# Two fixed experts in the first turn of each layer, with their weights loaded behind the mixer's output product

### What is the reference?

```python
def moe_ffn(t, router_w, router_b, w_gate, w_up, w_down, sh_gate, sh_up, sh_down):
    scores = jax.nn.sigmoid((t @ router_w).astype(jnp.float32))
    sel = scores + router_b.astype(jnp.float32)
...
    _, top_idx = lax.top_k(masked, TOP_K)
    top_w = jnp.take_along_axis(scores, top_idx, axis=-1)
    top_w = top_w / jnp.sum(top_w, axis=-1, keepdims=True) * ROUTED_SCALE
...
    shared = (jax.nn.silu(t @ sh_gate) * (t @ sh_up)) @ sh_down
    def body(acc, blk):
        e, tok, w = blk
        xb = t[tok]
        hid = jax.nn.silu(xb @ w_gate[e]) * (xb @ w_up[e])
        yb = (hid @ w_down[e]) * w[:, None].astype(t.dtype)
        return acc.at[tok].add(yb), None
```

### Which lines change?

The first two quarters of a layer's first turn go to experts 0 and 1, whatever the routing says. Their ranks are forced to 0 and 1 by a count for ranking of 16384 and 16383, and their six loads are issued in `mix_end`, behind the last output product and the stores of `v`. The third quarter's expert is the one with the most tokens of the rest; its loads are issued within the routing, as soon as the list of experts is written. The fourth keeps its place behind `s_sd`. The plan of the first turn changes with that: in layer 0 the fixed experts have one block each and the third expert two, in layer 1 the fixed experts share one block. The third quarter's buffer is now allocated before the routing, not behind it. The number of blocks of the first turn stays five and three.

```diff
--- before.py
+++ after.py
@@ -64,6 +64,7 @@
 
 
 
+
     def __init__(self, first, turn, stride):
         self.first, self.turn, self.stride = first, turn, stride
         self.entries = len(turn) * 2 // stride
@@ -77,7 +78,7 @@
             halves = [q for b in blocks for q in b]
             at = len(rank_h)
             if i < self.turns:
-                ranks = [0, 1, NE - 2, NE - 1] if i == 0 else [2 + (self.turns - 1) * q + i - 1 for q in range(UNROLL)]
+                ranks = list(range(UNROLL)) if i == 0 else [UNROLL + (self.turns - 1) * q + i - 1 for q in range(UNROLL)]
                 for q in range(UNROLL):
                     self.place[ranks[q]] = 64 * (at + halves.index(q)) + 1
                     self.room[ranks[q]] = 64 * halves.count(q)
@@ -96,8 +97,9 @@
 
 
 CONST = {}
-PLANS = (Plan([(0, 0), (0, 0), (1, 1), (1, 1), (2, 3)], [(0, 0), (1, 1), (2, 3)], 2),
-         Plan([(0, 0), (1, 1), (2, 3)], [(0, 1), (2, 3)], 1))
+PLANS = (Plan([(0, 0), (1, 1), (2, 2), (2, 2), (3, 3)], [(0, 0), (1, 1), (2, 3)], 2),
+         Plan([(0, 1), (2, 2), (3, 3)], [(0, 1), (2, 3)], 1))
+FIXED = 2
 
 
 def const_table():
@@ -117,6 +119,7 @@
         "group_rows": (i[:, None] % 32) == np.arange(2)[None, :],
         "eps": np.full((P, 1), EPS),
         "one": np.ones((P, 1)),
+        "fixed": np.where(i < FIXED, 16384 - i, 0)[:, None],
     }
     for dim in (ROPE, GD):
         half = dim // 2
@@ -494,6 +497,12 @@
 
                     for i in range(n):
                         store_v(i)
+                    sp.wait_ge(s_out, 2 * n)
+                    ring = self.ring[:].rearrange("p a n -> p (a n)")
+                    for q in range(FIXED):
+                        quarter = ring[:, q * 3 * KC * FF:(q + 1) * 3 * KC * FF]
+                        self.expert_gate_up(sp, layer, slice(q, q + 1), q, quarter)
+                        self.expert_down(sp, layer, slice(q, q + 1), q, quarter)
                     sp.wait_ge(s_rt, 64)
                     sp.wait_ge(s_v, 16 * n)
 
@@ -1234,6 +1243,8 @@
             self.w8 = self.sb(st, "weight8", [P, NT, TOPK])
             with ExitStack() as s0:
                 self.last_quarter = self.sb(s0, "ring_last", [P, 3 * words])
+                self.s_gu = [self.sem(s0, f"gate_up_loaded{j}") for j in range(UNROLL)]
+                self.s_dn = [self.sem(s0, f"down_loaded{j}") for j in range(UNROLL)]
                 self.s_shared = self.sem(s0, "shared_loaded")
                 shared = [self.last_quarter[:, i * words:(i + 1) * words] for i in range(2)], self.last_quarter[:, 2 * words:]
                 plan = PLANS[layer]
@@ -1244,6 +1255,9 @@
                 with ExitStack() as s1:
                     v = self.sb(s1, "v", [P, n, D])
                     self.mix_end(layer, mixed, w_out, v, vT, router, tables, shared)
+                ring = self.ring[:].rearrange("p a n -> p (a n)")
+                more = self.sb(s0, "ring_more", [P, 3 * words])
+                self.quarters = [ring[:, 0:3 * words], ring[:, 3 * words:], more[:], self.last_quarter[:]]
                 self.shared_hidden = self.sb(s0, "shared_hidden", [P, n, FF])
                 self.key = self.sb(s0, "slot_of_expert", [P, NT, NE])
                 self.weight = self.sb(s0, "weight_of_expert", [P, NT, NE])
@@ -1253,6 +1267,15 @@
                 plan = self.plan_projection(n) if carry else None
                 self.expert_turns(layer, n, vT, f, plan["at"]["dv"] + 1 if carry else 0)
             self.ffn_end(layer, n, f, plan, self.outputs(carry) if carry else None)
+
+    def expert_gate_up(self, sp, layer, e, q, quarter):
+        words, a = KC * FF, self.a
+        sp.dma_start(quarter[:, 0:words], a["exp_w_gate"][layer, e].rearrange("e (p c) n -> p (e c n)", c=KC)).then_inc(self.s_gu[q], 16)
+        sp.dma_start(quarter[:, words:2 * words], a["exp_w_up"][layer, e].rearrange("e (p c) n -> p (e c n)", c=KC)).then_inc(self.s_gu[q], 16)
+
+    def expert_down(self, sp, layer, e, q, quarter):
+        words = KC * FF
+        sp.dma_start(quarter[:, 2 * words:], self.a["exp_w_down"][layer, e].rearrange("e (p c) n -> p (e c n)", c=2)).then_inc(self.s_dn[q], 16)
 
     def route(self, layer, n, router, vT):
 
@@ -1275,6 +1298,7 @@
             plan = PLANS[layer]
             listed = plan.halves + plan.loads
             count = self.sb(st, "count", [NE, 1])
+            ranked = self.sb(st, "count_for_rank", [NE, 1])
             diagonal = self.sb(st, "count_diagonal", [NE, NE])
             above = self.sb(st, "has_more", [NE, NE])
             equal = self.sb(st, "has_equal", [NE, NE])
@@ -1295,10 +1319,19 @@
                 "exp_done", "dve_chain", "chosen_ready", "ranks", "diagonal_ready", "counts_wide",
                 "extra_ready", "extra_before", "listing_ready", "block_experts", "columns_ready", "columns_wide"))
             s_et, s_turned, s_chT, s_pl, s_place = (self.sem(st, x) for x in ("exp_turned", "chosen_turned", "chosen_T_ready", "places_counted", "places_ready"))
-            s_sg, s_ss = self.sem(st, "shared_gate_up"), self.sem(st, "shared_silu")
+            s_sg, s_ss, s_listed = self.sem(st, "shared_gate_up"), self.sem(st, "shared_silu"), self.sem(st, "experts_listed")
             LB, EB, RB, CB, XB, WB, SB = 6, 5, 0, 1, 2, 7, 3
             shared = self.last_quarter[:, 0:2 * KC * FF].rearrange("p (s c n) -> p c s n", s=2, c=KC)
             with nc.Block() as block:
+                @block.sync
+                def _(sp):
+                    sp.wait_ge(s_listed, 1)
+                    for q in range(FIXED, UNROLL - 1):
+                        n_load = plan.halves + q
+                        e = sp.value_load(self.block_expert[0:1, n_load:n_load + 1], min_val=0, max_val=NE - 1)
+                        self.expert_gate_up(sp, layer, bass.ds(e, 1), q, self.quarters[q])
+                        self.expert_down(sp, layer, bass.ds(e, 1), q, self.quarters[q])
+
                 @block.tensor
                 def _(pe):
                     pe.wait_ge(s_e, 1)
@@ -1408,13 +1441,14 @@
 
                     shared_hidden(0)
                     dve.wait_ge(s_rank, 1)
-                    chain(dve.tensor_copy(count[:], ps[0:NE, CB, 0:1]))
-                    dve.tensor_scalar(diagonal[:], self.k("ident")[0:NE, 0:NE], count[:], None, ALU.mult).then_inc(s_dg, 1)
+                    dve.tensor_copy(count[:], ps[0:NE, CB, 0:1])
+                    chain(dve.tensor_tensor(ranked[:], ps[0:NE, CB, 0:1], self.k("fixed")[0:NE, :], ALU.max))
+                    dve.tensor_scalar(diagonal[:], self.k("ident")[0:NE, 0:NE], ranked[:], None, ALU.mult).then_inc(s_dg, 1)
                     dve.wait_ge(s_cnt, 1)
 
                     counts = ps[0:NE, CB, 64:64 + NE]
-                    dve.tensor_scalar(above[:], counts, count[:], None, ALU.is_gt)
-                    chain(dve.scalar_tensor_tensor(equal[:], counts, count[:], self.k("tri_gt")[0:NE, 0:NE], ALU.is_equal, ALU.mult))
+                    dve.tensor_scalar(above[:], counts, ranked[:], None, ALU.is_gt)
+                    chain(dve.scalar_tensor_tensor(equal[:], counts, ranked[:], self.k("tri_gt")[0:NE, 0:NE], ALU.is_equal, ALU.mult))
                     chain(dve.tensor_tensor(above[:], above[:], equal[:], ALU.add))
                     chain(dve.tensor_reduce(rank[:], above[:], AX, ALU.add))
                     for i in range(2):
@@ -1445,7 +1479,7 @@
                     chain(dve.tensor_reduce(total[:, 1:2], one[:, 0:plan.more], AX, ALU.add))
                     chain(dve.tensor_scalar(self.turns[:], total[:, 1:2], float(plan.turns - 2), None, ALU.add))
                     dve.wait_ge(s_bx, 1)
-                    chain(dve.tensor_copy(self.block_expert[:], ps[0:1, XB, 0:listed]))
+                    dve.tensor_copy(self.block_expert[:], ps[0:1, XB, 0:listed]).then_inc(s_listed, 1)
 
                     dve.wait_ge(s_bc, 1)
                     key = self.key[:, 0:n, :]
@@ -1476,9 +1510,7 @@
         MOST = LEAD + B * (plan.turns + plan.more)
         words = KC * FF
         with ExitStack() as st:
-            more = self.sb(st, "ring_more", [P, 3 * words])
-            ring = self.ring[:].rearrange("p a n -> p (a n)")
-            quarter = [ring[:, 0:3 * words], ring[:, 3 * words:], more[:], self.last_quarter[:]]
+            quarter = self.quarters
             sh_T = self.sb(st, "shared_hidden_T", [P, 2, 2, P])
             s_end = self.sem(st, "pool_ended")
             s_sg, s_ss, s_sh, s_st_, s_sT, s_sd, s_sf = (self.sem(st, q) for q in (
@@ -1502,8 +1534,7 @@
             primer = self.sb(st, "primer", [1, B, 8])
             hit = self.shared_hidden[:, 0:2, :].rearrange("p t (k e) -> p (t k) e", e=NE)
             held = self.sb(st, "held", [P, 3 + B])
-            s_gu = [self.sem(st, f"gate_up_loaded{j}") for j in range(UNROLL)]
-            s_dn = [self.sem(st, f"down_loaded{j}") for j in range(UNROLL)]
+            s_gu, s_dn = self.s_gu, self.s_dn
```

(17 more changed lines are left out.)

### What did one profiled run look like?

The page is one execution under the profiler, slowest core; times in us unless marked ns, Lnnn a source line. Parts: engine busy times, 40 slices in busy tenths (PEclk is TensorE's granted clock), DMA queues, the critical chain, the costliest instruction groups (busy, mean ns, idle before and its releaser), DMA issues. The chain is left out here.

```text
span 2217.6 us, 24436 instructions
## 1 busy us (share of the span) xinstructions
PE 1795.5 (81%) x7192; PEld 863.3 (39%) x7192; DVE 742.2 (33%) x2439; ACT 441.9 (20%) x984; POOL 296.3 (13%) x417
## 2 busy tenths in 40 slices
PE   5999889789999999999839976576688778787781
PEld 1465554444444444444314434243343223232230
DVE  0353332544333333333155234342532121121214
ACT  2245442111111111111112113112111111111111
POOL 2002220011122121121100000121011111111110
PEclk7999999899999999999959988778789898898886
DMA  7033434046999999999793200535189999999995
GB/s 295 15 123 116 153 129 173 19 193 250 390 416 405 403 389 392 379 406 376 280 360 114 76 9 0 190 115 185 53 350 386 409 387 397 407 390 395 384 376 190
DMA packets 136029, 580.89 MB, mean 262 GB/s; under 512 B 27424, under 2 KB 29088, under 8 KB 82976
## 3 DMA queue, kind: packets, MB, share of 16 engines
q1 hardware_dynamic: 111616, 529.76, 60.3%
q0 software_dynamic: 24352, 50.38, 5.9%
HBM read 569.99 MB, written 47.81 MB: 279 GB/s over the span
## 5 line engine op out<-in xcount | busy, mean ns | idle before, releaser
L1667 PE MATMUL ps<-ring,x_T 128*128 128x512 f32 x576 | 265.2, 615 | 13.2 <-DMA ring<-in_exp_w_up 11.2
L1670 PE MATMUL ps<-ring_more,x_T 128*64 128x512 f32 x512 | 226.5, 595 | 2.0 <-DMA ring_last<-in_exp_w_up 2.0
L1670 PE MATMUL ps<-ring_last,x_T 128*64 128x512 f32 x512 | 226.6, 595 | 0.0
L1670 PE MATMUL ps<-ring,x_T 128*64 128x512 f32 x480 | 134.2, 722 | 113.6 <-DMA ring<-in_exp_w_up 113.6
L1788 DVE TENSOR_TENSOR hidden<-silu,ps 128x256 f32<-128x256 f32 x83 | 34.9, 421 | 425.2 <-ACT silu L1856 425.2
L1856 ACT ACTIVATE silu<-ps 128x256 f32<-128x256 f32 x83 | 31.9, 385 | 690.5 <-PE ps L1670 438.1
L1667 PEld LDWEIGHTS ps<-ring,x_T 128*128 128x128 f32 x576 | 109.9, 196 | 140.6 <-issue 140.5
L1598 POOL TENSOR_TENSOR held<-const 128x1 f32<-128x1 f32 x172 | 33.7, 198 | 916.3 <-ACT y L1902 874.9
L1902 ACT ACTIVATE y<-ps 128x512 f32<-128x512 f32 x166 | 90.1, 594 | 252.0 <-PE ps L1692 146.5
L1689 PE MATMUL ps<-ring,hidden_T 128*128 128x512 f32 x288 | 129.7, 593 | 0.0
L1792 DVE COPY hidden_T<-ps 128x256 f32<-128x256 f32 x83 | 35.2, 425 | 263.5 <-PE ps L1677 263.5
(11 more groups left out here) (361 smaller groups left out, 2472.9 us busy)
## 6 DMA issues: line engine op xcount, KB each, us to landing
ring<-in_exp_w_gate SPq DMA_DIRECT2D x64, 1024.0 KB, 11.0
ring<-in_exp_w_up SPq DMA_DIRECT2D x64, 1024.0 KB, 16.1
ring<-in_exp_w_down SPq DMA_DIRECT2D x64, 1024.0 KB, 22.6
ring<-in_ada_w SPq DMA_DIRECT2D x24, 2048.0 KB, 9.3
ring_more<-in_exp_w_gate SPq DMA_DIRECT2D x32, 1024.0 KB, 10.7
ring_more<-in_exp_w_up SPq DMA_DIRECT2D x32, 1024.0 KB, 18.8
ring_more<-in_exp_w_down SPq DMA_DIRECT2D x32, 1024.0 KB, 7.1
ring_last<-in_exp_w_gate SPq DMA_DIRECT2D x32, 1024.0 KB, 15.3
```

What stands on the lines that cost most here:

```text
L1667: mm = pe.matmul(ps[:, GUB, :], xT[:, of.j, c, :], gu[of.quarters[0]][:, c, :, :], start=(c == 0), stop=(c == KC - 1))
L1670: mm = pe.matmul(ps[halves[h], GUB, :], xT[:, of.j, c, halves[h]], gu[q][:, c, :, :], start=(c == 0), stop=(c == KC - 1))
```

### What were the times without the change?

| | |
|---|---|
| time, median of 3 runs | 2218.49 us (2217.88 to 2224.96) |
| profiled execution, own time | 2219.43 us |
| its span in the trace | 2217.6 us |
| TensorE busy | 1795.5 us (81%) |
| VectorE busy | 742.2 us (33%) |
| DMA, mean over the span | 262 GB/s, 580.89 MB |
| first expert load issued, layer 0 and layer 1 | at 456.6 us and at 1600.5 us |
| first gate and up product of a block, layer 0 and layer 1 | at 473.3 us and at 1614.3 us |

### What was predicted before the run?

The prediction took TensorE to bound layer 0's first blocks and the transfers to bound layer 1 from the fourth expert's load; 7 + 3 + 2.5 - 1 = 11.5 us of gain made 2207 us, between 2196 and 2219 us.

### Did it help?

New time over old: 1.014, so slower.

| | before | after |
|---|---|---|
| median of four runs each | 2220.58 us (2217.88 to 2224.96) | 2251.15 us (2249.01 to 2256.66) |
| ratio to before | 1 | 1.014, 95% interval 1.0113 to 1.0166 |
| span of the profiled execution | 2217.6 us | 2247.2 us |
| TensorE busy | 1795.5 us | 1831.5 us |
| DMA, moved in all | 580.89 MB | 593.47 MB |

The forecast was 2207 us; the time rose by about 31 us. The rows of the page show at once that more work is done. First the page before: its queues (packets, MB, share of the engines' time), the SiLU of a block (one per block) and the loads of the ring's two quarters.

What follows compares the result with a forecast made beforehand.

Steps and rivals of the forecast that it cites:

- The room of the second fullest expert: Layer 0, first turn: an expert outgrowing its new room adds a turn, 36 us, giving 2243 us; chance one in ten.
- Layer 0, ten microseconds from earlier reloads: Layer 0's experts: quarters freed earlier fill idle transfers, saving 7 us of TensorE's weight waits and 3 us of clock.
- Layer 1, 2.5 us: Layer 1's first turn: transfers set the pace from the fourth expert's load, which comes earlier by TensorE's gain, 2.5 us.
- The cost of the early loads and of one more VectorE operation, 1 us: Both layers: an extra VectorE operation per routing and instruction fetches beside the early loads cost 1 us together.

### Why was the prediction wrong?

The main cause of the outcome is one token. The change fixed experts 0 and 1 in the first turn of layer 0 and gave the second fullest of the ranked experts one block of 128 slots, where the kernel before had given it two. That expert has 129 tokens. The 129th went to an entry of an extra turn, and a turn can't be had in part: three blocks and four expert loads, 12.58 MB, were added, and layer 0 grew by 34.4 us (633.8 us in place of 599.4 us from the fourth expert's load to the next stage). The trace of the changed kernel rules out the other rooms of that turn: the blocks of experts 0 and 1 gathered 58 and 114 rows, of 128, and the fullest of the rest 168, of 256. Two runs show that the overflow is the whole loss. With 256 slots given back to that expert, in the same five blocks and with the changed loads, the kernel took 0.9995 of the time before (0.9981 to 1.0009). With the slots taken away in the kernel before and nothing else touched, it took 1.0157 (1.0122 to 1.0192), beside the change's own 1.014 (1.0113 to 1.0166).

Step by step:

- **The room of the second fullest expert.** The prediction named this as the strongest way to slower, priced it at 36 us, and gave it one chance in ten, with the sentence that the trace gives no counts. That was the step that failed, and it was false: the trace had the count. While the gather of layer 0's fourth block was in flight, the second block of just that expert, the software queue's 144 packets held one single packet of the size of a row, 143 being under 512 B. A block that exists for one row says that the expert has 129 tokens and that taking this block away overflows. The price was right, 36 us against 34.4 us here and 36.4 us in the run with only the room taken away. The time of this case, 2243 us, came out 8 us under the measured 2251.15 us, as a gain of 11 us was set against it that does not exist.
- **Layer 0, ten microseconds from earlier reloads.** The prediction reasoned that the transfers idled at a share of 0.63 and 0.84 in the first 72 us, that filling this would give a lead, and that the lead would later save 7 us of TensorE's waits for weights and 3 us of clock. The filling came (360 GB/s for 225 in the first 36 us, with the room given back), the saving in waits did not: in the next 36 us the transfers fell to 212 GB/s from 332, in the third they ran at 386 for 407, and the waits came to 15.1 us in place of 11.2 us. The 3 us of clock came about (a granted clock of 0.95 in two stretches of 36 us in place of four, 3.6 us at 1.8 us each, which is 0.05 of 36 us; one profile of each kernel), and the longer waits took them. Four quarters hold four experts, and a load can't start before the product that frees its quarter, so the transfers' lead was gone after 108 us. From the fourth expert's load to the next stage it took 599.8 us for 599.4 us: the term as a whole was worth nothing.
- **Layer 1, 2.5 us.** The size was about right where it was taken: TensorE's wait for the first gather, which no longer ran beside a weight load, fell from 3.99 us to 1.58 us, and the fourth expert's load came 2.7 us earlier (67.8 us behind the last store of `v`, from 70.5 us). That the fourth load holds back the rest was right too: the first three experts' nine megabytes are there by then, before and after. But the further claim, that the transfers set the pace from that moment, failed. With 4 MB issued some 10 us earlier, ahead of the fourth expert, the time was 0.9996 of before, against 0.9995 without it. The transfers fell to 174 GB/s from 408 where the next loads stood behind TensorE's products, and the third turn's first load came 106.7 us behind the last store of `v`, for 106.5 us. It is TensorE's pace through the first turn that sets that point. Whether the 2.7 us reached the end is not shown: from that store to the end it took 653.3 us with the room given back and 654.5 us before, but 657.4 us in the kernel with only layer 0's room taken away, whose layer 1 is the same as before.
- **The cost of the early loads and of one more VectorE operation, 1 us.** The prediction took this from no measurement. Nothing contradicts it: the operation takes 0.14 us in each routing of the changed kernel, the time from the last store of `v` to layer 0's fourth load was 88.1 us for 88.2 us, and the kernel with the room given back is level with before. What the instruction fetches cost was not measured.

So without the overflow the change makes no difference that these runs can show. The interval's lower end, 0.9981, allows a gain of about 4 us, not the 11.5 us of the forecast. In layer 0 TensorE had the shared expert to compute while the first experts loaded, and its first block's product had no wait for weights there; moving ahead a load that nothing waits for gave nothing.

What stays open is whether a lead of 2 to 3 us in layer 1 reaches the end, since one profile of each kernel differs by as much. Open too is how much of the lost lead in layer 1 is due to the room in the quarters and how much to the order in which SyncE issues the loads. With the 4 MB issued early, the gate and up weights of two quarters had been read 6.7 us before they were loaded again, as another load stood ahead of them.

### What carries over to other kernels?

Where work is dealt out in fixed rooms with an overflow pass, ask of each room that shrinks how full it is on the data, before anything else: the pass is all or nothing, and one row can cost a turn. The trace can know it, as here, in the bytes and packets of a gather that is alone on its queue. And before counting idle transfers as a lead, look at how many buffers there are: with each buffer reloaded only after its last reader, and the reloads issued in one order, the lead was gone after 108 us in layer 0 and by the third turn in layer 1, whatever the DMA share said.

### What did the hardware show beside that?

An indirect gather of a block left 144 packets however many rows it really read, here 128, 114, 58, 40 and one: the full one had 128 of a row's size, the one with a single row had 143 under 512 B. The gather of a single row is cheap but not free, 2.4 us from issue to landing, as this line of the kernel before has it, where the full one took 4.4 us:

```profile
x<-v_rows,from_row POOLq DMA_INDIRECT x1, 2.4
```

The transfers of the first two experts ran at 425 GB/s with nothing beside them in layer 1's routing:

```profile
1600.00:1610.00 10.00, 9.29 (x20) 4.04 (x19) 7.58 (x41) 1.66 (x2) 0.00 (x0) 0.69 1.01 425
```

The Trainium skill, "DMA: Bandwidth & Descriptors", section "Bandwidth", lists 425 GB/s for one transfer of 16 MB into SBUF, issued from GpSimd with a single core at work. This row of the changed kernel agrees, with transfers of 1 MB one behind the other, issued from SyncE.
